# Value projections and key norm of the dilated branch moved in among the attention's jobs on latent keys

**Profile.** One profiled execution on the slowest core, in us unless ns is written; L12 is line 12 of the kernel. 1 busy time (PEld: TensorE's weight loads), 2 busy tenths in 40 slices (PEclk: granted clock), 3 DMA queues, 4 the chain that ended last, 5 costly groups with the idle time before them and its releaser, 6 DMA issues.

```text
span 1839.9 us, 30928 instructions
## 1 busy us (share of the span) xinstructions
PE 1711.5 (93%) x12086; PEld 1498.0 (81%) x12086; DVE 1054.8 (57%) x1911; ACT 833.4 (45%) x1556; POOL 221.4 (12%) x175
## 2 busy tenths in 40 slices
PE   3799989899999998998789999988999999989998
PEld 1596557688888878995689999868999898689998
DVE  0625654744444445438655566665868657568775
ACT  1426762523232334226454445574545445745443
POOL 3300002100000022210000001002322200033321
PEclk7799999999999998999899999999999999999999
DMA  9325663433333333328346664513666536046663
GB/s 290 119 90 175 227 196 103 126 93 102 92 96 99 92 101 96 114 78 255 103 138 183 184 179 132 166 47 92 179 180 186 143 111 184 23 128 177 178 184 91
DMA packets 406255, 254.48 MB, mean 138 GB/s; under 512 B 8448, under 2 KB 405024, under 8 KB 406112
## 3 DMA queue, kind: packets, MB, share of 16 engines
q1 hardware_dynamic: 404576, 248.80, 46.2%
q0 software_dynamic: 1536, 3.71, 0.8%
HBM read 251.36 MB, written 1.11 MB: 137 GB/s over the span
## 4 chain that ended last, share of the span: by engine, by line
PE 86%; DVE 6%; ACT 3%; DMA 2%; issue 2%; POOL 1%; SPq 0%; DVEq 0%; ACTq 0%; POOLq 0%
PE bank L2067 70%; PE bank L2176 3%; PE bank L2187 2%; PE bank L2092 2%; PE bank L2197 2%; DVE WORK L1815 2%; PE bank L2046 2%; DMA raw<-ada_w 2%; PE bank L2078 1%; DVE parts L1073 1%; PE bank L2171 1%; PE bank L2203 1%; PE bank L2212 1%; ACT parts L1258 1%; PE bank L2126 1%
## 5 line engine op out<-in xcount | busy, mean ns | idle before, releaser
L2067 PE MATMUL bank<-AT,parts 128*128 128x256 f32 (+1 forms) x4704 | 689.1, 308 | 24.2 <-DVE AT L1061 9.5
L2067 PEld LDWEIGHTS bank<-AT,parts 128*128 128x128 f32 x4704 | 638.1, 192 | 73.9 <-issue 25.3
L1073 DVE TENSOR_TENSOR parts<-raw,parts 128x1024 fp32r<-128x1024 f32 (+1 forms) x324 | 442.9, 1393 | 182.3 <-ACT parts L1258 181.7
L1258 ACT ACTIVATE parts<-raw 128x1024 fp32r<-128x1024 f32 (+1 forms) x368 | 368.4, 1041 | 324.7 <-PE bank L2067 315.7
L2067 PE MATMUL bank<-HID,parts 128*128 128x256 f32 (+1 forms) x2592 | 401.9, 318 | 9.1 <-DVE HID L1712 9.1
L2067 PEld LDWEIGHTS bank<-HID,parts 128*128 128x128 f32 x2592 | 369.4, 193 | 39.9 <-DVE HID L1712 9.7
L2067 PE MATMUL bank<-parts,AT 128*128 128x256 f32 x2112 | 272.7, 292 | 27.2 <-DVE AT L1061 14.1
L2067 PEld LDWEIGHTS bank<-parts,AT 128*128 128x128 f32 x2112 | 265.7, 199 | 33.3 <-issue 12.6
L1073 POOL TENSOR_TENSOR parts<-raw,parts 128x1024 fp32r<-128x1024 f32 x44 | 105.9, 2407 | 519.7 <-ACT parts L1258 519.7
L1258 ACT ACTIVATE TOK<-bank 128x512 f32<-128x512 f32 (+2 forms) x160 | 71.4, 489 | 156.6 <-PE bank L2067 126.7
L1948 DVE SCALAR_TENSOR_TENSOR H<-bank,MOD,H 128x256 f32<-128x256 f32 x120 | 52.5, 479 | 152.1 <-PE bank L2067 152.1
(11 more groups left out here) (195 smaller groups left out, 1310.2 us busy)
## 6 DMA issues: line engine op xcount, KB each, us to landing
raw<-mlp_w SPq DMA_DIRECT2D x128, 512.0 KB, 4.2
raw<-ada_w SPq DMA_DIRECT2D x96, 512.0 KB, 4.8
raw<-w_up SPq DMA_DIRECT2D x88, 512.0 KB, 4.7
raw<-w_in SPq DMA_DIRECT2D x32, 512.0 KB, 4.7
raw<-w_down SPq DMA_DIRECT2D x32, 512.0 KB, 4.4
raw<-odd_w_in SPq DMA_DIRECT2D x24, 512.0 KB, 3.7
raw<-w_out SPq DMA_DIRECT2D x16, 512.0 KB, 4.8
raw<-even_w_in SPq DMA_DIRECT2D x12, 512.0 KB, 4.9
```

Of the source, the lines that this page charges most:

```text
L1073: ng.tensor_tensor(chunk_part(c, 1), chunk_raw(c), chunk_part(c, 0).bitcast(F32), ALU.subtract)\
L1258: return nc.scalar.activation(o, i, ACT.Copy)
L2067: ins = MM(out, stay, move, start=kt == 0 and i == 0, stop=kt == kts - 1 and i == 2)
```

**Old kernel.**

| | us |
|---|---|
| median of three runs | 1840.15 (1838.61 to 1840.72) |
| profiled execution, its own time | 1841.7 |
| its span | 1839.9 |
| TensorE (PE) busy | 1711.5 (93% of the span) |
| VectorE (DVE) busy | 1054.8 (57%) |
| ScalarE (ACT) busy | 833.4 (45%) |
| GpSimd (POOL) busy | 221.4 (12%) |

**Reference program.**

```python
for l in range(DEPTH):                                  # DEPTH = 2
    h = rmsnorm(x, attn_norm[l])
    c_q, c_kv, k_r, q_d, k_d, v_d = jnp.split(h @ w_in[l], split_at, axis=-1)
    o_a = mla_mixer(c_q, c_kv, k_r, cos, sin, g_cq[l], g_ckv[l], w_uq[l], w_ukv[l],
                    g_mla_q[l], g_mla_k[l])
    q_d = rmsnorm(q_d.reshape(B, S, DIL_HEADS, DIL_HD), g_dil_q[l])
    k_d = rmsnorm(k_d.reshape(B, S, DIL_HEADS, DIL_HD), g_dil_k[l])
    v_d = v_d.reshape(B, S, DIL_HEADS, DIL_HD)
    o_b = dilated_attention(q_d, k_d, v_d, rel_bias)
    mixed = jnp.concatenate([o_a.reshape(B, S, -1), o_b.reshape(B, S, -1)], axis=-1)
    x = x + mixed @ w_out[l]
    x = x + conv_ffn(rmsnorm(x, ffn_norm[l]), w_up[l], conv_w[l], conv_b[l], w_down[l])
```

**Modification.** The norm of the dilated keys (`post`, `tail`, their transposes) and the projections `dil` 4 and 5 leave their places ahead of the attention. They now stand behind its steps 0, 2 and 4.

```diff
-    def attention(jobs, fill=()):
+    def attention(jobs, fill=(), between={}):
...
             while put_in < len(fill) and put_in * n < (i + 1) * len(fill):
                 put(fill[put_in])
                 put_in += 1
+            for stand in between.get(i, ()):
+                stand()
...
         dil(3)
-        post("dk")
         turns("mq")
-        dil(4)
-        tail("dk")
         turns("mk")
-        dil(5)
-        turns("dk")
         attention([job(kind=k, layer=2 + l, h=h + i, b=b, keys=256) for k in "MN" for h in range(0, 8, 2)
-                   for b in range(TB) for i in range(2)])
+                   for b in range(TB) for i in range(2)],
+                  between={0: [lambda: post("dk"), lambda: dil(4)], 2: [lambda: tail("dk")],
+                           4: [lambda: turns("dk"), lambda: dil(5)]})
```

**After the run.** The kernel needs nearly the same time, 0.44% more.

The changed kernel takes 1847.36 us (median of five runs, 1845.93 to 1851.22) against 1840.15 us (1838.61 to 1840.72). The ratio is 1.0044, with a 95% interval of 1.0029 to 1.0058: slower by about 7 us. Busy times are nearly the same (PE 1710.0 us, VectorE 1054.3, ScalarE 833.9), and so is the number of instructions.

The account below looks back on a forecast made before the run. It took TensorE, with holes, to bound the kernel. The 5 us a pass of hole and slow clock would be regained and lost again, plus an estimated 0.5 us in each of two passes: 1841 us, range 1836 to 1846.

Parts of the forecast that it names:

- the hole of 3.43 us: First pass, second block: TensorE idle before one value projection; stays, as latent key transposes wait for the same VectorE eviction.
- the gain at the first softmax: First softmax hidden under a moved projection: 2.26 us and part of the slow clock could come back.
- the hole of 2.26 us: TensorE idle behind the first scores, waiting for the first softmax; with the slow clock an estimated 5 us a pass.
- the slow clock: Granted clock 0.58 from 1207 to 1214 us; a row of four score matmuls takes 1.91 us against 1.03 later.
- a new wait: Behind the moved projection, its eviction and two chunks' splitting (2.00 us ScalarE, 2.36 us VectorE) precede the next pair's maxima.
- a new hole of 2 us: Behind the moved projection: 5.6 us to the second pair's softmax, TensorE work for about 3.6; the clock falls again.
- the other outcome that the prediction weighed: Clock stays up because a projection precedes the hole: 2 us a pass back, 1836 us; faster by over 0.2%: 0.22.
- an estimated 0.5 us more in each pass: Net sum of the attention's start: the 5 us are lost again, and 0.5 us more in each of two passes.
- the key norm delays a later pair: Inside the attention, the moved key norm delays the fourth pair in the same way; no separate size given.
- engines keep their program order: VectorE and ScalarE work in program order: eviction and splitting behind the moved projection first, then the next maxima and exponentials.

**Why the prediction was wrong.**

**The main cause.** The kernel became 7.2 us slower because the second value projection took the splitting of two weight chunks with it into the attention (ScalarE makes the high fp32r parts of the chunks, VectorE the low ones), where TensorE runs dry while the two engines split. From the sixth pair of scores, the first that TensorE computes behind this projection, to the output projection each pass takes 31.1 us instead of 28.15; that is 5.95 of the 6.31 us that the two traced passes lose. With the splitting cut from 1024 to 8 columns, and the projection and the key norm left where the change put them, the stretch takes 28.20 us. With the splitting cut in this way in the kernel before and in the changed kernel, the difference between the two falls from 7.2 to 3.3 us, and what is left stands ahead of the sixth pair. With the splitting of the two chunks put later, the part from the sixth to the fifteenth pair takes 17.52 us, as before the change (17.63), and not 20.61. The kernel as a whole got no faster by that (1857.87 us, on a chip where the kernel before takes 1846.86), since the cost came back behind the fifteenth pair. With the second value projection alone back ahead of the attention the stretch takes 28.7 us, but the kernel 1849.93, since TensorE then waits 3.34 us ahead of the first scores.

**That the hole of 3.43 us stays: right.** Ahead of one value projection TensorE waited for a VectorE eviction; now the transposes of the latent keys wait for it, 3.38 us in the first pass and 3.33 in the second. In the second pass the first scores wait 0.98 us more for evictions of the latent keys, which the prediction did not have.

**That the gain at the first softmax is lost again behind the first moved projection: right in kind and nearly in size.** The prediction hid the first softmax under the moved projection, which could give back the hole of 2.26 us and part of the slow clock, and then lost as much to a new wait. It put the old hole and the slow clock behind it at 5 us a pass; with the splitting cut to 8 columns in the kernel before, the stretch from the first scores to the sixth pair is 4.87 us shorter in the first pass and 4.98 in the second. It reckoned 5.6 us from the moved projection's end to the second pair's softmax, and so a new hole of 2 us. The trace shows 5.70 us (1202.01 - 1196.31) and a hole of 2.67. The granted clock behind it is 0.73, so the other outcome that the prediction weighed, a clock that stays up, did not come. In sum it had 0.5 us more than before in each pass; up to the sixth pair the passes take 0.61 us more and 0.25 us less. That this is so near nothing is in part luck, for it is a balance of two larger amounts. Without the splitting the two passes get 8.74 us shorter there in the kernel before and 5.23 in the changed kernel, so the moved splitting costs 3.51 us less than the one in the old place; and 3.87 us are lost that remain without splitting.

**The step that failed.** The prediction reckoned the new wait for one projection only, and closed its sum at "an estimated 0.5 us more in each pass". The change moves two projections, and the second brings its own eviction and splitting in the same way, 19 us further on (1216.04 - 1197.08): 2.00 us on ScalarE and 2.36 us on VectorE, after which the maxima of the sixth pair start 4.37 us behind the start of their scores' row. That term was left out. It measures 2.97 us in the first pass and 2.98 in the second; with it the forecast would have been about 1847 us, and 1847.36 was measured. (That the two agree this well is chance: the traced passes lose 6.31 us, the medians differ by 7.2.)

**That the key norm delays a later pair: right in kind.** The prediction had it delay the fourth pair as the projection delays the second. In the changed kernel it shows as a hole of 0.53 us in the first pass and 1.23 in the second, and without the splitting two holes of about 2.0 us in all stand around it in each pass. Putting the key norm back ahead of the attention did not help; the kernel then took 1856.75 us. There the norm has no projection beside it, and TensorE waits 3.57 and 4.73 us for it, together 8.30 us, where the two passes lose 10.06 us against the changed kernel.

**What the hole of 2.26 us was.** Behind the first scores of the kernel before TensorE waits 2.26 us, and the prediction put that down to the first softmax. It was splitting too: in the kernel before with the four chunks' splitting cut to 8 columns there is no such hole, the granted clock from the first scores to the sixth pair is 1.00 instead of 0.74, and the kernel takes 1833.07 us beside 1840.43. So there was one splitting hole in each pass before the change, behind the last projection, and there are two after it. The other two chunks had been split, at no cost that the trace shows, while TensorE did the key transposes and the last projection.

**That engines keep their program order.** In the trace the maximum that TensorE needed began at 1219.48 us, as VectorE's splitting ahead of it ended (1217.20 us and 2.36 us long). VectorE had been idle for 5.81 us ahead of that splitting, waiting for ScalarE's half of it, although the scores for the maximum were done by about 1216.14. The Trainium skill, in "TensorE: Matmul & The Clock Gate", in the table at its head, gives VectorE and ScalarE strict first-in, first-out queues. The trace agrees for VectorE: the maximum did not pass the waiting splitting in the 1.06 us from 1216.14 to 1217.20.

**What stays open.** Without the splitting the changed kernel's passes are still 3.56 us longer in total than those of the kernel before, all of it ahead of the sixth pair. Holes of 0.58 and 1.44 us a pass around the key norm stand there in the trace and would make up 4 us, but no run took the key norm away without changing what covers what.

**What to carry to other kernels.**

Before work is moved into a hole, ask what the hole waits for, and list what moves along with the work: here a projection carries an eviction and the splitting of the next weights, and these occupy the very engines on which the attention's chain of maxima and exponentials runs. In the kernel before, the splitting of two chunks cost nothing visible while TensorE had transposes and a projection of 6 us to run. Moved among the attention's short dependent jobs it cost 3.0 to 4.0 us of TensorE's time a pass, at each of the two places where its cost could be separated, though it keeps VectorE for only 2.36 us. Reckon such a cost once for every unit that is moved.

**What the runs showed of the hardware that was not expected.**

The prediction had a hole and the slow clock behind it as one sum; the runs show the shares. A hole costs more than its length when the clock falls behind it. In the kernel before, the stretch from the first scores to the sixth pair took 13.06 us at a mean granted clock of 0.74, with TensorE busy for 10.43 us. Without the splitting it took 8.19 us at 1.00, with 7.95 us busy for about the same matmul records (50 in each). So of 4.87 us, 2.48 are the slower clock's longer matmuls (10.43 - 7.95), about as much as the holes themselves (2.63 - 0.24 = 2.39). Behind the hole of 2.26 us the granted clock is 0.50 from 1208 to 1212 us, the lower of its two levels (1.2 GHz against 2.4). Not every hole is followed by this: in the kernel after the two holes of 1.00 and 0.95 us lie in a stretch, 1215.11 to 1221.50 us, with a granted clock of 1.00.
